# Reordered start-up loads, and record loads in ScalarE's queue with three buffers, in a hybrid decoder layer

## The edit

At the start, SyncE loads only the first block of x and the gain; the bias tables and small constants (CONST2) come later in its order, behind the next blocks of x, and VectorE prepares the bias (NBA) later. GpSimd's queue holds pieces 4, 6 and 8 of w_in until blocks 1, 2 and 3 of x have landed. The first pair does all four value blocks before its keys. The loads of records and of the pooled part are issued by ScalarE instead of SyncE, and records have three buffers instead of two. The plan of the mixing is stretched: block b's load stands at t - 20 + 4.2 b, with 6.5 us to its first use; in the second half both loads of a pair stand at T - 5, and the pooled part of a pair's second block at T + 0.2. One buffer of the gates moves to make room.

```diff
--- before.py
+++ after.py
@@ -105,7 +105,8 @@
 def plan_attention():
     at(-60, "CONST")
     at(-59, "TBL", EXPSET)
-    at(-58, "NBA")
+    at(-16, "CONST2")
+    at(12, "NBA")
     for z in range(32):
         tau = norm_source(z)
         at(norm_source(z - 3) - 1.8 if z >= 3 else -50 + z, "X", z)
@@ -119,9 +120,11 @@
                 at(tau + 0.5 * hf + 0.61, "TAIL", z, hf)
     t = 0
     for p in range(8):
+
+        halves = ((0, 1, 2, 3), ()) if p == 0 else ((0, 1), (2, 3))
         for half in range(2):
-            for q in range(2):
-                t = fill(t, FILL, "V2", p, 2 * half + q)
+            for q in halves[half]:
+                t = fill(t, FILL, "V2", p, q)
             for h in range(4):
                 t = fill(t, FILL / 2, "K2", p, half, h)
         for h in range(4):
@@ -168,21 +171,21 @@
             if n == 3:
                 at(tm + 1.5, "MO", c)
     for b in range(8):
-        mix_block(0, b, max(last_items + 9.0 + 2.0 * b, t - 15 + 2.6 * b))
+        mix_block(0, b, t - 20 + 4.2 * b)
     return t
 
 
 def mix_block(t, b, tau, fe=None):
 
     at(tau, "RL", t, b)
-    f = tau + 3.0 if fe is None else fe
+    f = tau + 6.5 if fe is None else fe
     at(f, "FC", t, b)
     at(f + 1.0, "FE", t, b)
     at(f + 1.1, "FD", t, b)
-    at(f + 4.5, "MT", t, b, 0)
-    at(f + 5.1, "E", ("MT", t, b, 0))
-    at(f + 4.7, "MT", t, b, 1)
-    at(f + 5.3, "E", ("MT", t, b, 1))
+    at(f + 5.5, "MT", t, b, 0)
+    at(f + 6.1, "E", ("MT", t, b, 0))
+    at(f + 5.7, "MT", t, b, 1)
+    at(f + 6.3, "E", ("MT", t, b, 1))
 
 
 def norm_h(t, which, b, tau):
@@ -268,8 +271,8 @@
                 at(T + 8.0 + 3 * n, "YS", t, bb)
             if t == 0:
                 for n, bb in enumerate((b - 1, b)):
-                    at(T - 4 + 0.2 * n, "MP", 1, bb)
-                    mix_block(1, bb, T - 3.9 + 0.2 * n, T + 3.9 + 0.1 * n)
+                    at(T + (0.2 if bb == b else -7.5), "MP", 1, bb)
+                    mix_block(1, bb, T - 5 + 0.2 * n, T + 3.9 + 0.1 * n)
             if b < 7:
                 at(T + 5.6, "TBL", SIGSET)
     return T
@@ -495,9 +498,9 @@
         yb = [sb(f"yb{i}", [128, D], F32, R + 8192 * i) for i in range(2)]
         ppb = sb("ppb", [128, 2, D], BF16, R + 16 * K1)
         pTb = sb("pTb", [128, 2, 1024], BF16, R + 24 * K1)
-        recf = [sb(f"recf{i}", [128, 12, 66], F32, SCR + 3200 * i) for i in range(2)]
+        recf = [sb(f"recf{i}", [128, 12, 66], F32, SCR + 3200 * i) for i in range(3)]
         recb = [r[:].bitcast(BF16) for r in recf]
-        sg = [sb("sg0", [128, 512], F32, SCR + 6400), sb("sg1", [128, 512], F32, R + 61 * K1),
+        sg = [sb("sg0", [128, 512], F32, R + 65 * K1), sb("sg1", [128, 512], F32, R + 61 * K1),
               sb("sg2", [128, 512], F32, R + 63 * K1)]
         banks = [nc.alloc_psum_tensor(f"bank{i}", [128, 512], F32) for i in range(8)]
 
@@ -518,7 +521,7 @@
         rec_out = [sig(f"rec_out{i}") for i in range(8)]
         summed, pooled_done = sig("summed"), sig("pooled_done")
         pmix_out, pmix_in = [sig(f"pmix_out{i}") for i in range(2)], [sig(f"pmix_in{i}") for i in range(8)]
-        rec_in = [sig(f"rec_in{i}") for i in range(2)]
+        rec_in = [sig(f"rec_in{i}") for i in range(3)]
         fac_small, fac_exp, scaled = sig("fac_small"), sig("fac_exp"), sig("scaled")
         h_in = [[sig(f"h_in{b}_{s}") for s in range(3)] for b in range(8)]
         h_added, gated, ff_made, times = sig("h_added"), sig("gated"), sig("ff_made"), sig("times")
@@ -751,7 +754,7 @@
                     bv = psum(s).bitcast(BF16)
                     for q in range(8 if hf == 0 else 4):
                         hd = 8 * hf + q
-                        inst = nc.tensor.transpose(bv[:, q * 128:(q + 1) * 128], recb[b % 2][:, hd, 0:128], identb[:])
+                        inst = nc.tensor.transpose(bv[:, q * 128:(q + 1) * 128], recb[(8 * t + b) % 3][:, hd, 0:128], identb[:])
                     inst.then_inc(filled.sem, filled.tick(s))
                 elif k == "HT":
                     _, t, w, b, hf = s
@@ -1028,6 +1031,27 @@
                     if 8 * t + b >= 2:
                         act.wait_ge(scaled, divmod(8 * t + b - 2, 8))
                     nc.scalar.activation(fexp[b % 2][:], fdif[b % 2][:], AF.Exp, scale=-1.0).then_inc(fac_exp.sem, fac_exp.tick((t, b)))
+                elif k == "RL":
+                    _, t, b = s
+                    B = 8 * t + b
+                    if t == 0:
+                        if b == 0:
+                            for i in range(len(ITEMS) - 8, len(ITEMS)):
+                                act.wait_ge(rec_out[i % 8], i)
+                            for i in range(len(ITEMS) - 4, len(ITEMS)):
+                                act.wait_ge(weighed, i)
+                                act.wait_ge(copied(("PV", i)), ("PV", i))
+                    if B >= 3:
+                        act.wait_ge(filled, ("MT", *divmod(B - 3, 8), 1))
+                    nc.scalar.dma_start(out=recf[(8 * t + b) % 3][:].rearrange("p h c -> p (h c)"), in_=rec_d[B * 128:(B + 1) * 128, :]
+                                      ).then_inc(rec_in[(8 * t + b) % 3].sem, rec_in[(8 * t + b) % 3].tick((t, b), 16))
+                elif k == "MP":
+                    _, t, b = s
+                    if b == 0:
+                        act.wait_ge(pmix_out[0], 0)
+                        act.wait_ge(pmix_out[1], 1)
+                    act.wait_ge(filled, ("LG", 0, b, 3))
+                    nc.scalar.dma_start(out=hn[:, 0:4, b, :], in_=pmix_d[b]).then_inc(pmix_in[b].sem, pmix_in[b].tick(1, 16))
                 elif k == "E":
                     f = s[1]
                     if f[0] in ("G", "LG"):
@@ -1036,7 +1060,6 @@
                         if i >= 3:
                             wait_gate_used(act, GATES[i - 3])
                         elif i == 0:
-                            act.wait_ge(rec_in[1], (0, 7))
                             act.wait_ge(scaled, (0, 7))
                         nc.scalar.activation(sg[i % 3][:], psum(f), AF.Silu if f[0] == "G" else AF.Sigmoid
                                              ).then_inc(gated.sem, gated.tick(f))
@@ -1163,8 +1186,8 @@
                     _, t, b = s
                     if 8 * t + b > 0:
                         dve.wait_ge(fac_small, (*divmod(8 * t + b - 1, 8), "dif"))
-                    dve.wait_ge(rec_in[b % 2], (t, b))
-                    rv = recf[b % 2]
+                    dve.wait_ge(rec_in[(8 * t + b) % 3], (t, b))
+                    rv = recf[(8 * t + b) % 3]
                     mn = rv[:, :, 64]
                     small = lambda tag, inst: inst.then_inc(fac_small.sem, fac_small.tick((t, b, tag)))
                     small("m1", nc.vector.tensor_tensor(out=fmin[:], in0=mn[:, 0:4], in1=mn[:, 4:8], op=ALU.min))
@@ -1195,7 +1218,7 @@
                                                          in0=fexp[b % 2][:].rearrange("p (g j) -> p g j", g=3),
                                                          in1=fsum[:].unsqueeze(1).broadcast_to([128, 3, 4]), op=ALU.mult))
                     dve.wait_ge(fac_small, (t, b, "fac"))
-                    nc.vector.tensor_tensor(out=recb[b % 2][:, :, 0:128], in0=recb[b % 2][:, :, 0:128],
+                    nc.vector.tensor_tensor(out=recb[(8 * t + b) % 3][:, :, 0:128], in0=recb[(8 * t + b) % 3][:, :, 0:128],
                                             in1=ffac[:].unsqueeze(2).broadcast_to([128, 12, 128]), op=ALU.mult
                                             ).then_inc(scaled.sem, scaled.tick((t, b)))
                 elif k == "HM":
@@ -1312,6 +1335,9 @@
                 c = ("L", t, 0, 0)
                 pos[CHUNKS.index(c)] = t
             for n, (_, c) in enumerate(todo):
+                if n in (4, 6, 8):
+                    z = n // 2 - 1
+                    pool.wait_ge(xb_in[z % 3], z)
                 if n == 12:
                     pool.wait_ge(consts_pool, "identb")
                     nc.gpsimd.dma_start(out=poolw[:], in_=poolw_d).then_inc(consts_pool.sem, consts_pool.tick("poolw", 16))
@@ -1340,6 +1366,7 @@
                 if k == "CONST":
                     nc.sync.dma_start(out=xb[0][:], in_=xs_row(0)).then_inc(xb_in[0].sem, xb_in[0].tick(0, 16))
                     nc.sync.dma_start(out=gba[:], in_=gb_d[0]).then_inc(gba_in.sem, gba_in.tick(0, 16))
+                elif k == "CONST2":
                     nc.sync.dma_start(out=nba[:], in_=bias_d[2].rearrange("h p n -> p h n")).then_inc(nba_in.sem, nba_in.tick(0, 16))
                     for dst, src in ((rcnt, rcnt_d), (pscale, pscale_d), (hpos, hpos_d)):
                         nc.sync.dma_start(out=dst[:], in_=src).then_inc(consts_in.sem, consts_in.tick("all", 16))
@@ -1390,29 +1417,6 @@
                         sp.wait_ge(copied_act, ("M", c, n))
                     nc.sync.dma_start(out=pmix_d.rearrange("b p c n -> c p b n")[c], in_=mo[c % 2][:]
```

(23 more changed lines are left out.)

## The computation

```
xn   = rms_norm(x, norm_mix_g)
proj = xn @ w_in                       # 2048 -> 5120: u_pool 512 | q | k | v, 1536 each
y_pool = pool_mixer(u_pool)            # trailing means over 2, 4, 8, 16 tokens, minus the token, @ pool_w, * pool_scale
y_attn = dilated_mixture_attention(q, k, v)   # 3 groups of 4 heads, dilation 1, 4, 16, band of 128 steps
         # each group's output is weighted by its share of the softmax denominators over the groups
h = x + concat(y_pool, y_attn) @ w_out
h = h + (silu(rms_norm(h) @ w_gate) * (rms_norm(h) @ w_up)) @ w_down      # D_FF = 5632
h = h + sigmoid(rms_norm(h) @ w_ple_gate) * (p @ w_ple_proj)
y = rms_norm(h, final_norm_g)
```

## The kernel as it stood

| | |
|---|---|
| time, median of 3 | 3347.46 us (3347.03 to 3832.83) |
| the profiled execution's own time | 3348.08 us |
| its span, slowest core | 3346.2 us (cores 3335.6 to 3346.2) |
| TensorE busy | 3179.6 us (95%) |
| VectorE busy | 912.8 us (27%) |
| ScalarE busy | 723.9 us (22%) |
| chain that ended last | TensorE 91%, DMA 3%, VectorE 3%, ScalarE 2% |

### One profiled run, no edit

How to read it: one execution, slowest core, us unless ns; L and a number is a source line. 1 busy time by engine, 2 the same in 40 slices (tenths; PEclk the granted TensorE clock), 3 DMA queues, 4 the chain that set the end, 5 groups by cost and what they waited for, 6 DMA issues and landing times.

```text
span 3346.2 us, 39976 instructions; the slowest of 8 cores (3335.6 to 3346.2 us)
## 1 busy us (share of the span) xinstructions
PE 3179.6 (95%) x16713; PEld 1602.5 (48%) x17008; DVE 912.8 (27%) x1683; ACT 723.9 (22%) x1572; POOL 199.2 (6%) x378
## 2 busy tenths in 40 slices
PE   4999999999879999999999999699999999999998
PEld 2777644655434444444444444244444444444443
DVE  2444213223543012112012054532121021021245
ACT  3555313223424100000000042413000000000234
POOL 0000000000000000000000000000000000000000
PEclk9999999999989999999999999899999999999999
DMA  8333522132263644444445535765444435435452
GB/s 199 105 108 108 83 44 42 24 61 40 50 175 53 112 76 78 78 72 83 76 69 87 89 54 105 171 170 103 78 72 82 76 69 87 77 63 88 70 88 101
DMA packets 102788, 290.00 MB, mean 87 GB/s; under 512 B 35536, under 2 KB 39248, under 8 KB 95568
## 3 DMA queue, kind: packets, MB, share of 16 engines
q0 software_dynamic: 54368, 196.27, 36.1%
q1 hardware_dynamic: 48240, 91.15, 8.7%
HBM read 459.31 MB, written 24.31 MB: 145 GB/s over the span
## 4 chain that ended last, share of the span: by engine, by line
PE 91%; DMA 3%; DVE 3%; ACT 2%; issue 2%; SPq 0%; DVEq 0%; ACTq 0%
PE bank L604 49%; PE bank L623 37%; DMA recf<-rec_d 2%; DMA xb<-xs 1%; PE bank L762 1%; PE bank L729 1%; PE bank L701 1%; PE bank L808 1%; PE bank L636 1%; DVE recf L1198 1%; PE bank L709 1%; ACT xn L991 0%; PE bank L698 0%; ACT H L842 0%; ACT prob L1023 0%
## 5 line engine op out<-in xcount | busy, mean ns | idle before, releaser
L604 PE MATMUL bank<-hn,wn 128*128 128x512 bf16 x5516 | 1211.4, 379 | 6.1
L604 PEld LDWEIGHTS bank<-hn,wn 128*128 128x128 bf16 x5632 | 550.9, 98 | 663.5
L623 PE MATMUL bank<-wn,ff 128*128 128x512 bf16 x2758 | 607.8, 379 | 3.1
L1041 ACT ACTIVATE sg<-bank 128x512 f32<-128x512 f32 x240 | 143.1, 596 | 1695.7 <-PE bank L604 1579.8
L623 PE MATMUL bank<-wn,hn 128*128 128x512 bf16 x2001 | 459.4, 383 | 6.6 <-ACT mo L927 3.8
L623 PEld LDWEIGHTS bank<-wn,ff 128*128 128x128 bf16 x2816 | 275.0, 98 | 329.4
L1246 DVE TENSOR_TENSOR ff<-sg,bank 128x512 bf16<-128x512 f32 x176 | 121.0, 687 | 1082.0 <-PE bank L604 1082.0
L604 PE MATMUL bank<-xa,wn 128*128 128x512 bf16 (+1 forms) x2267 | 406.8, 335 | 8.5 <-ACT uT L912 4.6
L623 PEld LDWEIGHTS bank<-wn,hn 128*128 128x128 bf16 x2048 | 201.7, 99 | 247.3 <-issue 14.6
L604 PEld LDWEIGHTS bank<-xa,wn 128*128 128x128 bf16 x2304 | 225.6, 99 | 163.4 <-issue 10.9
L1229 DVE TENSOR_TENSOR h<-bank,h 128x512 f32<-128x512 f32 x256 | 175.9, 691 | 406.7 <-PE bank L623 406.6
(11 more groups left out here) (97 smaller groups left out, 1729.4 us busy)
## 6 DMA issues: line engine op xcount, KB each, us to landing
wn<-wg POOLq DMA_DIRECT2D x88, 512.0 KB, 7.3
wn<-wu POOLq DMA_DIRECT2D x88, 512.0 KB, 7.9
wn<-wd POOLq DMA_DIRECT2D x88, 512.0 KB, 5.3
xb<-xs SPq DMA_DIRECT2D x32, 1024.0 KB, 5.7
wn<-wi POOLq DMA_DIRECT2D x40, 512.0 KB, 15.8
wn<-wo POOLq DMA_DIRECT2D x32, 512.0 KB, 11.0
wn<-wl POOLq DMA_DIRECT2D x32, 512.0 KB, 10.7
out<-yb SPq DMA_DIRECT2D x16, 1024.0 KB, 4.2
```

What stands on the lines that cost most here:

```text
L604: inst = nc.tensor.matmul(dst, lhs(k), rhs(k), start=(k == 0), stop=(k == KC - 1))
L623: inst = nc.tensor.matmul(dst, lhs(k), slots_n[SLOT[c]][:, kk, :], start=(n == 0 and kk == 0 and not begun), stop=(n == len(cs) - 1 and kk ...
L1041: nc.scalar.activation(sg[i % 3][:], psum(f), AF.Silu if f[0] == "G" else AF.Sigmoid).then_inc(gated.sem, gated.tick(f))
```

## Expected

The prediction took TensorE as busy 95% of the span, so only its holes could be won back: 18 + 12 + 25 = 55 us, discounted to 50 us for colliding transfers, giving 3297 us, 8 in 10 between 3275 and 3323 us.

## Timing with the edit

Change in run time: -0.44%.

The changed kernel takes 3339.52 us in the median, against 3347.72 us before in the same comparison. The ratio is 0.9956, 95% interval 0.9936 to 0.9976: 0.4% faster, where 1.5% was forecast, and above the forecast range of 3275 to 3323 us.

What follows compares the result with a forecast made beforehand.

Steps and rivals of the forecast that it cites:

- 18 us at the start: Start of the kernel: constants behind x let projections begin near 28 us, not 50.7 us; 18 us taken of a possible 25.
- 12 us in the mixing: Mixing before the first w_out blocks: third buffer, earlier loads and spread transposes remove most of VectorE's 7.66 and 9.89 us waits.
- 25 us at the seam: Seam between the halves: record load in ScalarE's queue, asked sooner, gives 22 us, plus 3 us for the low clock after the hole.
- low sixties: Start: the first pair, 35 us of TensorE work, can't end before this, given about 54 us of transfers; before, some 88 us.
- about 10 us: Seam: time for the record load to land from ScalarE's queue, before its use, where it took 28.93 us.
- The rival named: Both seams: ScalarE blocks on record-buffer waits, its gate and copy work comes late, full DMA gives nothing back; about 3360 us.

## Review

### Why the prediction was wrong

The prediction said 3297 us, from 18 us at the start, 12 us in the mixing and 25 us at the seam, cut to 50 us. Measured were 3339.5 us, 8 us faster than before. The main cause is in two parts. First, of 41 us gained on undisturbed cores 12 us were lost again in the gate stage of the first half, because transposes and copies planned 1.0 us later fell behind another activation: with that shift alone undone the kernel took 3307 to 3315 us where the change takes 3320 us, and with the shift alone put into the kernel before it took 3354.5 us for 3347 us. Second, in eight of the twelve executions behind the median at least one pair of cores ended late, and the kernel took 3334 to 3340 us and not 3320 us; in the one of them that was profiled, the late pair had run at a granted clock of 0.81 for 161 us. In a second comparison only one of nine executions of the same kernel was disturbed so, and the change took 3320 us, 27 us (0.8%) less than before. That would have been inside the forecast range, but not by the forecast's account: by stage, start and seam gave 20 us less than their terms, the mixing gave 6 us more, and 12 us were lost in a stage that was not in the sum.

Step by step:

- Start, 18 us forecast: wrong in size. The stage ended 9.7 us sooner, and the kernel's time gained 7 us by it (taken out of the change: 3327 us for 3320 us; put into the kernel before alone: 3340 us for 3347 us). That the second block of x comes first and projections begin near 28 us was right (27.0 us). The step that failed is the end of the first pair, taken from the sum of transfers, "low sixties". It ended at 83.9 us, from 92.0 us before. The 35 us of TensorE work in that sum were too few: before the change the pair took 41 us from its first projection, and after it 57 us, of which TensorE waited 13 us. So of 24 us of head start 16 us were lost within the pair. The sum held only what pair 0 itself needs, but engines run in order, and the next pair's blocks stand between. The table of TensorE's waits, 20 to 90 us (us in total, times, longest), and three lines of the timeline after show it (the wait of 9.2 us ends before the first projection):

```profile
PE bank L639 <- DVE xn L1101: 9.2, 1, 9.2
PE bank L607 <- ACT K L857: 5.4, 1, 5.4
PE bank L626 <- DMA wn<-wi: 4.0, 2, 2.3
PE bank L607 <- DVE V L851: 2.5, 1, 2.5
```

```profile
60.68 1.91 ACT L994 ACTIVATE xn<-xb 128x2048 bf16<-128x2048 f32 x1 [13.70 <-DMA xb<-xs]
...
63.15 0.63 ACT L857 CAST K<-bank 128x256 bf16<-128x256 f32 x2
63.65 3.57 PE L607 MATMUL bank<-H,wn 128*128 128x256 bf16 x16 [5.41 <-ACT K L857]
```

  ScalarE waits 13.70 us for a block of the second pair, with the copies of the first pair's keys queued behind that activation, and TensorE waits 5.41 us for the copies. VectorE did the same on a smaller scale: it waited 7.56 us for the small constants, now behind the first blocks of x in the queue, with a copy of values behind it, which cost TensorE the 2.5 us of the last line of the table.
- Mixing, 12 us forecast: right in kind, low in size; the stage gave 18 us (185.6 to 167.8 us). The two waits for records of 7.66 and 9.89 us are gone from the chain, and what stays in it is VectorE's pooling, as forecast. Three things were forecast to do this, a third buffer, loads asked for sooner and transposes spread out, and no run separates them; the other queue had no part, since with the loads back in SyncE's queue the stage took 168 us too.
- Seam, 25 us forecast: right in kind, too large; the stage gave 14 us (145.7 to 131.9 us). The failed step is the landing in "about 10 us". The loads were asked for at 2113.9 us and were there at 2126.2 and 2133.3 us, 12 and 18 us later, with the DMA engines full (share 1.01 from 2120 to 2140 us). In core 0 after:

```profile
2113.92 1.08 ACTq L1046 DMA_DIRECT2D recf<-rec_d  x2
...
2126.24 0.17 DVE L1193 TENSOR_TENSOR fmin<-recf 128x4 f32<-128x4 f32 x1 [1.80 <-DMA recf<-rec_d]
...
2133.32 0.17 DVE L1193 TENSOR_TENSOR fmin<-recf 128x4 f32<-128x4 f32 x1 [6.50 <-DMA recf<-rec_d]
```

  The reason given, ScalarE's own queue, was wrong too: with these loads back in SyncE's queue and everything else kept the kernel took 3322 us, 2 us more, and the seam stage 134.5 us, still 11 us less than before. What gave those 11 us are the loads' earlier places in the plan and the third buffer, together. The Trainium skill, DMA: Bandwidth & Descriptors, section "Queues, rings and completion order", says that each DMA engine takes turns between the queues that have work for it and that SyncE's and ScalarE's queues lie on the same 16 engines. The runs agree as far as they go: with the records in SyncE's queue TensorE waited 3.05 and 3.91 us for h, with the records in ScalarE's it waited 8.44 us for them, and the DMA share was 0.94 to 1.02 in the 40 us of the seam both times.
- The gate stage, not in the sum: plus 12 us (141.1 to 153.5 us). At each of its three pair borders TensorE waited 3.5 to 3.7 us for a copy where it had waited 0.7 to 0.9 us, and the granted clock fell for longer: over 80 us of the stage in core 0 it was 0.87 on average, and 0.98 with the transposes and copies back at their old places. The diff moved four offsets of a shared helper, and the prediction read them for the first half only. It could have been found before any run, by setting the copies' new place, T + 10.0, against the next block's sum of squares at T + 9.8.
- The rival named, that ScalarE blocks in order, had the right engine and the wrong instruction: no load of records held it, a sum of squares ahead of the copies did. And it did so at the pair borders and at the start, not by much at the mixing.
- The clock of 0.81, not foreseen. What brings it stays open. It isn't the gate stage's holes alone: with the same late transposes no pair of cores ended late in ten executions of the kernel before and in six with the record loads in SyncE's queue. It isn't TensorE at work beside full DMA engines at the seam alone either, since it began before that at 2101 us, and in other profiles at 30 to 42 us, at 3206 us and at 3308 us. Judged by late pairs of cores, it came in eight of twelve and one of nine executions of the change, in two of nine with the start alone and, not profiled, in one of nineteen of the kernel before (3371.9 us, cores 2 and 3 at 3362 and 3370 us beside 3335 to 3350 us). The chip, the moment, the new start and the new seam all remain possible causes; no comparison changed one of them alone in enough executions to tell.

On undisturbed cores the account closes: 9.7 + 17.8 + 13.8 - 12.4 is 28.9 us, beside 29.5 us between the medians of the cores' spans and 27 us between the slowest cores. With the transposes' shift undone it is 38 us (3347.1 to 3308.8 us), still short of the 50 us forecast by the start and the seam.

### What to carry to other kernels

When a diff changes the offsets of a shared plan or helper, list every caller and check, for each, which instruction of the same engine now comes first: here 1.0 us in a plan cost 11 us, since a copy fell behind an activation that waited 6.78 us for another engine. When a gain is worked out from the end of a transfer queue, ask as well what the in-order engines will wait for ahead of the work that the transfers release. With the DMA engines full, another queue changed who waits and gave 2 us back; an earlier place in the plan together with a third buffer gave 11 us at the same spot. Whether less traffic in that stretch would give more was not tried.

### What the runs showed of the hardware

TensorE's granted clock has a third value in these traces, 0.81, between 1.0 (the level of 2.4 GHz) and 0.5 (the level of 1.2 GHz). Five such stretches stand in three profiled executions: cores 4 and 5 from 2101 to 2262 us; cores 4 and 5 from 42 to 203 us, and cores 6 and 7 of the same execution from 3308 us to the end; cores 2 and 3 from 30 to 301 us, and cores 0 and 1 of the same execution from 3206 us for 117 and 121 us. Each time the two cores of a pair began within about 1 us of each other, while the other cores showed only 1.0 and 0.5, and within most stretches too the clock fell to 0.5 at holes. Pairs that had it for 160 us ended 10 to 25 us after undisturbed cores. In one execution that was not profiled all four pairs ended late, at 3331 to 3338 us.

The Trainium skill, TensorE: Matmul & The Clock Gate, section "Seeing it yourself", describes a peak-current limiter that takes a whole die to 13/16 of 2.4 GHz, 0.8125, when three of its cores run dense matmuls, and holds it while the load lasts. The value agrees with the clock records, and the longest executions agree with the rest: in the changed kernel's of 3895.6 us all four cores of one die had a mean clock of 0.82 to 0.83. The short stretches don't: two cores of four had it (4 and 5 at 3337 us beside 6 and 7 at 3313 and 3316 us), it ended while the same load went on, and in most executions, with eight dense cores, no core ended late.
